# Token projection of an encoder block: q and k of two tiles by seven block products

**Profiler page.** How to read it: one execution, slowest core, us unless ns; L and a number is a source line. 1 busy time by engine, 2 the same in 40 slices (tenths; PEclk the granted TensorE clock), 3 DMA queues, 4 the chain that set the end, 5 groups by cost and what they waited for, 6 DMA issues and landing times. The chain is left out here.

```text
span 2635.8 us, 87195 instructions
## 1 busy us (share of the span) xinstructions
PE 2468.8 (94%) x36856; PEld 1548.2 (59%) x36857; DVE 1331.0 (50%) x2608; ACT 1039.9 (39%) x2084; POOL 831.6 (32%) x944
## 2 busy tenths in 40 slices
PE   7999999999999999688889898997899999999998
PEld 3444444444467777577778764554466666666665
DVE  2333344444699999466667636775322222222222
ACT  1111110000277777566666544444233333333333
POOL 0000033000100000566666614332344444444443
PEclk9999999999999999899999999997899999999999
DMA  4212220212512212111111106634599998889993
GB/s 149 60 60 60 60 68 32 80 48 70 160 30 82 78 23 96 37 39 45 42 45 47 49 12 198 200 128 176 167 325 310 344 310 299 302 305 370 307 324 81
DMA packets 227530, 370.17 MB, mean 140 GB/s; under 512 B 35201, under 2 KB 116609, under 8 KB 224610
## 3 DMA queue, kind: packets, MB, share of 16 engines
q1 hardware_dynamic: 213378, 328.72, 36.3%
q0 software_dynamic: 13920, 38.03, 6.0%
HBM read 296.17 MB, written 70.52 MB: 139 GB/s over the span
## 5 line engine op out<-in xcount | busy, mean ns | idle before, releaser
L2638 PE MATMUL gu_ps<-gate_up_,xT 128*32 128x256 f32 x6336 | 360.7, 379 | 6.7 <-issue 5.7
L353 PE MATMUL ps<-low,high 128*128 128x512 f32 x768 | 337.1, 596 | 2.5 <-issue 2.5
L2715 DVE STREAM_TRANSPOSE xT<-xg 128x256 f32<-128x256 f32 x145 | 95.5, 659 | 441.2 <-PE gu_ps L2638 434.1
L2693 ACT COPY y<-y_ps 32x256 f32<-32x256 f32 x576 | 210.1, 365 | 227.6 <-PE y_ps L2647 215.5
L2638 PEld LDWEIGHTS gu_ps<-gate_up_,xT 128*32 128x32 f32 x6336 | 211.3, 110 | 140.4 <-issue 12.7
L2647 PE MATMUL y_ps<-down_,hT 128*32 128x256 f32 x4608 | 275.7, 379 | 1.7 <-ACT y L2693 1.7
L2606 POOL DMA_INDIRECT out<-y,put x144 | 194.5, 1351 | 192.0 <-ACT y L2693 186.6
L353 PEld LDWEIGHTS ps<-low,high 128*128 128x128 f32 x768 | 144.4, 191 | 173.1 <-issue 173.1
L849 DVE TENSOR_TENSOR_SCAN h_all<-h_all 128x512 f32<-128x512 f32 x192 | 242.9, 1324 | 1.7 <-ACT h_all L807 1.5
L2598 POOL DMA_INDIRECT xg<-h,take x146 | 144.8, 991 | 251.6 <-DVE h L2729 228.4
L2647 PEld LDWEIGHTS y_ps<-down_,hT 128*32 128x32 f32 x4608 | 154.9, 110 | 95.7 <-ACT y L2693 2.2
(11 more groups left out here) (387 smaller groups left out, 4816.3 us busy)
## 6 DMA issues: line engine op xcount, KB each, us to landing
down_<-in_w_exp_down SPq DMA_DIRECT2D x128, 512.0 KB
gate_up_<-in_w_exp_gate SPq DMA_DIRECT2D x88, 512.0 KB
gate_up_<-in_w_exp_up SPq DMA_DIRECT2D x88, 512.0 KB
high<-in_w_exp_gate SPq DMA_DIRECT2D x40, 512.0 KB
high<-in_w_exp_up SPq DMA_DIRECT2D x40, 512.0 KB
pT<-low SPq DMA_DIRECT2D x13, 1024.0 KB, 3.9
rkv<-pT SPq DMA_DIRECT2D x96, 128.0 KB, 2.5
high<-in_x SPq DMA_DIRECT2D x16, 512.0 KB, 4.1
```

What stands on the lines that cost most here:

```text
L353: done = pe.matmul(qkv_ps[:, part, :], hT[:, s, k, :], w_sb[:, k, part * SBW:(part + 1) * SBW], start=(k == 0), stop=(k == KT - 1))
L2638: last = pe.matmul(gu_ps[QUARTERS[q], 0:2 * P].rearrange("t (x f) -> t x f", x=2), xT[:, k * ROWS:(k + 1) * ROWS], w_gu[s][:, k, :, q * P: ...
L2693: last = act.copy(y[j][:, q * 256:(q + 1) * 256], y_ps[QUARTERS[q], 0:256])
L2715: dve.transpose(xT[:, :].rearrange("p (k t) -> p k t", k=KT), xg[j][:, :].rearrange("t (p k) -> t k p", k=KT))
```

**Old kernel.**

- time, median of 3 runs: 2641.97 us (2637.13 to 2644.83)
- the profiled execution: 2637.86 us, its span 2635.8 us
- TensorE (PE) busy, whole span: 2468.8 us (94%)
- PE busy from 60 to 340 us (token stage): 280.00 of 280.00 us
- VectorE (DVE) busy from 60 to 340 us: 90.47 us
- ScalarE (ACT) busy from 60 to 340 us: 54.02 us
- GpSimd (POOL) busy from 60 to 340 us: 21.43 us
- granted TensorE clock from 60 to 340 us: 1.00 of full speed
- first product of the token stage, first of the next: 15.34 us, 373.59 us

**Task.**

```python
h = rms_norm(x, norm1_gain[l])
proj = h @ w_in[l]                       # (2048 x 1024) @ (1024 x 3264)
sb = proj[..., :SB_COLS]                 # SB_COLS = 1536: q, k, v of 512 columns each
q = rms_norm(sb[..., :SB_WIDTH].reshape(B, S, SB_HEADS, HEAD_DIM), sb_q_gain[l]).transpose(0, 2, 1, 3)
k = rms_norm(sb[..., SB_WIDTH:2 * SB_WIDTH].reshape(B, S, SB_HEADS, HEAD_DIM), sb_k_gain[l]).transpose(0, 2, 1, 3)
v = sb[..., 2 * SB_WIDTH:].reshape(B, S, SB_HEADS, HEAD_DIM).transpose(0, 2, 1, 3)
```

**Change tried.** The tiles are taken two at a time. With the rows of a pair as A (2 tiles x 2 halves of the inner dimension) and the weights as B (2 halves x q, k), q and k of the pair are made by seven products of half the inner dimension (four products of 128x128 by 128x512 each) in place of eight. VectorE makes four sums of the weights once; GpSimd makes four sums of the rows for each pair; VectorE puts the seven results together from three banks, where ScalarE copies out only the first. v is made as before, at the head of the pair, and for the last tile after the seven. VectorE writes the gained rows straight into `h_all`, and GpSimd's copy goes. The rows of tiles 0 and 1 are loaded ahead of the weights, and the weights come in the order v, k, q in two halves, with the rows of tiles 2 and 3 between k and q. q and k of both tiles are normalised after the seventh product and turned behind the v products of the next pair. The loops are written out. The tile `w_fourth` is shared with the next stage, as are two semaphores.

```diff
-        load(0, 0)
+        load(0)
         with nc.allow_non_contiguous_dma("a small vector, once"):
...
+        load(1)
+        load_w(2, 0, KT, wv_loaded)
+        load_w(1, 0, KT, wk_loaded)
+        for t in (2, 3):
+            sp.wait_ge(x_turned, t - 1)
+            load(t)
+        for half in range(2):
+            load_w(0, half * HALF_K, (half + 1) * HALF_K, wq_loaded[half])
...
     def on_gpsimd(pool):
...
-                pool.tensor_copy(h_all[:, :, bass.ds(t * P, P)], hT[:, s, :, :]).then_inc(h_kept, 1)
+        for p in range(TILE_PAIRS):
+            first, second = [[rows(2 * p + a, half) for half in range(2)] for a in range(2)]
+            pool.wait_ge(h_kept, 2 * p + 2)
+            if p >= 1:
+                pool.wait_ge(made, made_of(p - 1, P7))
+            pool.tensor_tensor(S1, second[0], second[1], ALU.add).then_inc(row_summed, 1)
+            pool.drain()
+            pool.tensor_tensor(S2, S1, first[0], ALU.subtract).then_inc(row_summed, 1)
+            pool.tensor_tensor(S3, first[0], second[0], ALU.subtract).then_inc(row_summed, 1)
+            pool.drain()
+            if p >= 1:
+                pool.wait_ge(made, made_of(p - 1, P3))
+            pool.tensor_tensor(S4, first[1], S2, ALU.subtract).then_inc(row_summed, 1)
...
     def on_vector(dve):
...
+        def one_pair(p):
+            t = 2 * p
+            to11, to12, to21, to22 = [qkv[:, s, a, :] for s in range(2) for a in range(2)]
+            early = 0 if p < TILE_PAIRS - 1 else 1
+            dve.wait_ge(copied, copied_of(p, 3 - early))
+            dve.wait_ge(made, made_of(p, P6 - early))
+            dve.tensor_tensor(to12, to11, BANK_B, ALU.add).then_inc(taken, 1)
+            dve.drain()
+            if t + 2 < NT:
+                keep_h(t + 2)
+            if p == 0:
+                scale_x(3)
+            dve.wait_ge(made, made_of(p, P7 - early))
+            dve.tensor_tensor(to21, to12, BANK_B, ALU.add).then_inc(taken, 1)
+            dve.tensor_tensor(to12, to12, BANK_C, ALU.add)
+            dve.drain()
+            dve.tensor_tensor(to22, to21, BANK_C, ALU.add).then_inc(taken, 1)
+            dve.wait_ge(made, made_of(p, P2 - early))
+            dve.tensor_tensor(to11, to11, BANK_A, ALU.add).then_inc(taken, 1)
+            if t + 3 < NT:
+                keep_h(t + 3)
+            if t + 4 < NT:
+                scale_x(t + 4)
+            dve.wait_ge(made, made_of(p, P3 - early))
+            dve.tensor_tensor(to12, to12, BANK_B, ALU.add).then_inc(taken, 1)
+            dve.drain()
+            square_qk(0)
+            dve.wait_ge(made, made_of(p, P4 - early))
+            dve.tensor_tensor(to21, to21, BANK_A, ALU.add).then_inc(taken, 1)
+            dve.drain()
+            square_qk(1)
+            norm_qk(t)
+            norm_qk(t + 1)
+            if t + 5 < NT:
+                scale_x(t + 5)
...
     def on_tensor(pe):
...
+        def one_pair(p):
+            t = 2 * p
+            last = p == TILE_PAIRS - 1
+            v_product(t)
+            if p >= 1:
+                turn_qk(pe, t - 2)
+            if not last:
+                v_product(t + 1)
+                if p >= 1:
+                    turn_qk(pe, t - 1)
...
+            block_products(BANK_A, rows(t, 0), lambda k: w_q[0][:, k, :])
+            if last:
+                turn_qk(pe, t - 1)
...
+            block_products(BANK_B, row_sums[:, 1, :, :], lambda k: T2[:, k, :])
+            if t + 2 < NT:
+                turn_x(t + 2)
+            block_products(BANK_C, row_sums[:, 0, :, :], lambda k: T1[:, k, :])
+            pe.wait_ge(taken, taken_of(p, 1))
+            block_products(BANK_B, row_sums[:, 2, :, :], lambda k: T3[:, k, :])
...
+            block_products(BANK_A, rows(t, 1), lambda k: w_q[1][:, k, :])
+            if t + 3 < NT:
+                turn_x(t + 3)
...
+            block_products(BANK_B, row_sums[:, 3, :, :], lambda k: w_k[1][:, k, :])
+            pe.wait_ge(taken, taken_of(p, 4))
+            block_products(BANK_A, rows(t + 1, 1), lambda k: T4[k])
+            if last:
+                v_product(t + 1)
+                turn_qk(pe, t)
```

More of the change, by code:

```diff
@@ L153, in project_tokens @@
     qkT = front.high[:, 9 * D:10 * D].rearrange("p (c t) -> p c t", t=P)
+    rkv_flat = rec.rkv[:, :, :, :, :].rearrange("p m a s t -> p (m a s t)")
+    SUM = HALF_K * SBW
+    w_q, w_k = [[w_sb[:, half * HALF_K:(half + 1) * HALF_K, a * SBW:(a + 1) * SBW] for half in range(2)] for a in range(2)]
+    T1 = w_k[0]
+    T2, T3 = [rkv_flat[:, j * SUM:(j + 1) * SUM].rearrange("p (k c) -> p k c", c=SBW) for j in range(2)]
+    T4 = [rkv_flat[:, 2 * SUM:2 * SUM + SBW], front.fourth[:, :], rec.lora[:, :, :].rearrange("p a t -> p (a t)"), rec.chunk_reset[:, :]]
     gain = sb("gain", [P, KT])
@@ L158, in project_tokens @@
     rstd = sb("rstd", [P, 1])
[L159 to L160 removed]
+    qk_sum = sb("qk_sum", [P, 2, 16])
+    qk_root = sb("qk_root", [P, 2, 16])
     qk_rstd = sb("qk_rstd", [P, 16])
@@ L164, in project_tokens @@
     xT_ps = front.ps[:, 0:2, :].rearrange("p b (k t) -> p (b k) t", t=P)
-    qkv_ps = front.ps[:, 2:5, :]
-    qkT_ps = front.ps[:, 5:7, :].rearrange("p b (c t) -> p (b c) t", t=P)
+    v_ps = front.ps[:, 2, :]
+    BANK_A, BANK_B, BANK_C = [front.ps[:, b, :] for b in (3, 4, 5)]
+    qkT_ps = front.ps[:, 6:8, :].rearrange("p b (c t) -> p (b c) t", t=P)
     consts = sem("p1_consts")
-    w_loaded = [sem(f"p1_w_loaded{part}") for part in range(3)]
+    wq_loaded = [sem(f"p1_wq_loaded{half}") for half in range(2)]
+    wk_loaded, wv_loaded = sem("p1_wk_loaded"), sem("p1_wv_loaded")
     x_loaded = [sem(f"p1_x_loaded{s}") for s in range(2)]
@@ L173, in project_tokens @@
     x_turned = sem("p1_x_turned")
-    h_ready = sem("p1_h_ready")
-    gains = sem("p1_gains")
-    h_kept, projected, qkv_copied = front.h_kept, front.projected, front.qkv_copied
+    gain_loaded = sem("p1_gain_loaded")
+    h_kept, made, copied, taken, row_summed = front.h_kept, front.projected, front.qkv_copied, front.taken, front.summed
     qk_summed = sem("p1_qk_summed")
@@ new lines, in project_tokens, with made_of, copied_of, taken_of @@
+    V0, V1, P1, P6, P5, P7, P2, P3, P4 = range(1, 10)
+    LAST_P1, LAST_V1 = 2, 9
+    WQ_AND_GAINS = 48
+    def made_of(p, n):
+        return 9 * p + n
+    def copied_of(p, n):
+        return 3 * p + n
+    def taken_of(p, n):
+        return 4 + 6 * p + n
+    def sums_of(p, n):
+        return 4 * p + n
+    assert made_of(TILE_PAIRS, 0) == front.TOKENS_MADE and copied_of(TILE_PAIRS, 0) == front.TOKENS_COPIED
+    assert taken_of(TILE_PAIRS, 0) == front.TOKENS_TAKEN and sums_of(TILE_PAIRS, 0) == front.TOKENS_SUMMED
@@ new lines, in rows, with load, load_w, store_v @@
+    def rows(t, half):
+        return h_all[:, half * HALF_K:(half + 1) * HALF_K, t * P:(t + 1) * P]
+    def on_sync(sp, first_weights):
+        def load(t):
+            sp.dma_start(x_t[:, t % 2, :], x[0, t * P:(t + 1) * P, :]).then_inc(x_loaded[t % 2], 16)
+        def load_w(part, first, last, loaded):
+            cols = slice(part * SBW, (part + 1) * SBW)
+            sp.dma_start(w_sb[:, first:last, cols], w_in[0, first * P:last * P, cols].rearrange("(k p) c -> p k c", p=P)).then_inc(loaded, 16)
+        def store_v(t):
+            sp.wait_ge(copied, copied_of(t // 2, 1 + t % 2))
+            sp.dma_start(v_dram[t * P + 1:(t + 1) * P + 1, :], qkv[:, t % 2, 2, :]).then_inc(stored, 16)
+        def store_qk(t):
+            sp.wait_ge(qkT_ready, t + 1)
+            sp.dma_start(qT_v[:, :, t * P:(t + 1) * P], qkT[:, 0:4, :]).then_inc(stored, 16)
+            sp.dma_start(kT_v[:, :, t * P:(t + 1) * P], qkT[:, 4:8, :]).then_inc(stored, 16)
+        load(0)
+        with nc.allow_non_contiguous_dma("a small vector, once"):
+            sp.dma_start(gain[:, :], norm1_gain[0, :].rearrange("(k p) -> p k", p=P)).then_inc(gain_loaded, 16)
+        load(1)
[6 more added lines that the diff above has]
+            load_w(0, half * HALF_K, (half + 1) * HALF_K, wq_loaded[half])
+        sp.dma_start(qk_gain[:, 0, :], sb_q_gain[0, :].partition_broadcast(P)).then_inc(wq_loaded[1], 16)
+        sp.dma_start(qk_gain[:, 1, :], sb_k_gain[0, :].partition_broadcast(P)).then_inc(wq_loaded[1], 16)
@@ L209, in on_sync @@
         sp.dma_start(v_dram[0:1, :], no_row[:, :]).then_inc(front.edged, 16)
[L210 to L215, removed]
+        for p in range(TILE_PAIRS - 1):
+            for t in (2 * p, 2 * p + 1):
+                store_v(t)
+                if p >= 1:
+                    store_qk(t - 2)
+            for t in (2 * p + 4, 2 * p + 5):
+                if t < NT:
+                    sp.wait_ge(x_turned, t - 1)
+                    load(t)
+        store_v(NT - 2)
+        store_qk(NT - 4)
+        store_qk(NT - 3)
+        sp.wait_ge(copied, copied_of(TILE_PAIRS - 1, 3))
+        sp.dma_start(v_dram[(NT - 1) * P + 1:NT * P + 1, :], qkv[:, 1, 2, :]).then_inc(stored, 16)
         for t in (NT - 2, NT - 1):
-            store(t, t % 2)
+            store_qk(t)
```

(208 more changed lines are left out.)

71 lines of the change are left out of this document (27 added, 44 removed).

**Forecast.** TensorE was taken to bound the kernel where the change acts. Products save 27.5 us, 0.9 and 0.8 us cancel, and 1 us is allowed for slips: 2642 - 26 = 2616 us, between 2609 and 2625.

**After the run.** Change in run time: -0.63%.

The changed kernel took 2626.11 us (median of 4 runs, 2623.90 to 2627.97) against 2643.40 us for the kernel before (4 runs, 2637.13 to 2646.91). The ratio is 0.9937, with a 95% interval of 0.9916 to 0.9958: 17.3 us, or 0.6%, faster. 2616 us was forecast, and the measured time lies just above the range of 2609 to 2625. The profiled execution took 2627.03 us.

What follows compares the result with a forecast made beforehand.

Steps and rivals of the forecast that it cites:

- Four products fewer per pair of tiles: Token stage, TensorE: 28 q and k products per pair instead of 32, over eight pairs 27.5 us less on the path.
- The wait of the second product of v for the copy of the first: Token stage, before the first turn of q: about 0.8 us added, cancelling the 0.9 us of the turn that leaves.
- VectorE's sums and norms fit beside TensorE: Token stage: nearly all added work hides; tightest, about 6.6 us against a v product of 6.87; 1 us allowed for slips.
- The rival: Token stage: VectorE's longer chain misses TensorE in every pair, 36 us over eight, ending at 2652 us; slower given 0.04.
- The slow start stays: Start of the token stage: products still begin slowly, 32 records taking 16.28 us against 13.9 later.
- the sum of 26: Token stage: 27.5 us from fewer products, with 0.9 and 0.8 us cancelling and 1 us allowed for slips.
- The handover loses nothing: From token stage to next stage: VectorE's sums for the next stage begin no later than before.
- So 26 us should pass through to the end.: Whole kernel: the token stage's 26 us gain reaches the end, 2642 - 26 = 2616 us.

**Why the prediction was wrong.**

**The main cause.** The change makes the token projection 29.3 us shorter: the next stage begins at 344.26 us instead of 373.59. But about 12 us are lost again 1,200 us later, in the stage of the output projection, which no line of the diff touches and which took 281.9 us instead of 269.9 in the profiled executions. TensorE's program has another length, so the 16 KB blocks in which its instructions are fetched end elsewhere, and in that stage the fetches fell among the stores of the normalised rows. A fetch took about 0.9 us, and in the second to the fifth pair of tiles one store each ended 1.6 to 2.1 us later than the same store before; that both used one DMA engine is inferred from the packets and not shown. The load of the next rows of x waits for that store; VectorE waited 13.3 us for rows instead of 5.2, TensorE 14.3 us for VectorE instead of 6.4, and after two of these waits its granted clock fell to 1.2 GHz for 3.4 us each. Two runs show it from two sides. With 112 unused instructions hidden in TensorE's program in the stage behind the token projection, which move the fetches and left the arrival at the output projection where it was (1576.9 us against 1576.0), the changed kernel took 2615.9 us instead of 2626.1, and the stage 272.0 us. With four buffers instead of two for the rows of x, so that late stores hold no load, it took 2611.8 us, though stores were still late. The same four buffers gave the kernel before at most 0.2% (ratio 0.9993, 0.9979 to 1.0007), so they are no gain of their own: they let the gain of the token stage through, 27.3 us between the two kernels that have them.

Point by point:

- *Four products fewer per pair of tiles, 27.5 us in all.* Right: a pair took 41.34 us instead of 44.70, 3.36 us less, and eight of these are 26.9 us. The wait of the second product of v for the copy of the first, put at 0.8 us, was 0.68.
- *VectorE's sums and norms fit beside TensorE, with 1 us for slips.* Right: TensorE waited 0.1 us for them in 15 turns. GpSimd's row sums took 1.3 to 2.0 us each and held nobody up. The rival, 4.5 us of new waits in every pair, didn't happen.
- *The slow start stays.* Wrong, in the good direction: the first product began at 13.90 us instead of 15.34, since the first tile was normalised without waiting for the gains of q and k, and the slow first products cost 1.1 us (8.13 us for what later takes 7.03) where they had cost 2.4. Two turns had run ahead of them instead of one. With that the token stage gave 29.3 us, 3.3 more than the sum of 26: luck, without which the total would have lain further above the range.
- *The handover loses nothing.* Right for the next stage: its seven-product part began at 372.61 us instead of 401.93, again 29.3 us earlier.
- *"So 26 us should pass through to the end."* This is the step that failed. The only reason given was that the next stage's sums begin no later; that all stages behind it would keep their length was taken for granted, and a loss there was put at nothing. In fact the output projection lost 12 us as told above. A further 5.3 us were lost in the time mixing in the two profiled executions (540.3 us instead of 535.0).

The 5.3 us of the time mixing stay open. The changed kernel with the hidden instructions also took 540.3 us there, the one with four buffers 535.3, and the one with 112 instructions at its start 535.6; the four profiled executions of the kernel before and its variants took 534.6 to 535.7. The two versions with 112 added instructions fetch at the same places of this stage's program, so these places alone don't explain the difference. All are single executions, and none of the experiments isolates a cause. The medians differ by 17.3 us, which is 29.3 less 12.0, but the spread of some 5 us to either side in the runs of before forbids reading that to the microsecond. Nor was the reverse of the main effect had in full size: the same hidden instructions in the kernel before made its stage about 2.5 us longer (272.4 us) and its time no longer by any measurable amount. So the fetches explain about 10 of the 12 us that the changed kernel lost in this stage; they don't cost as much wherever they fall among stores. In the changed kernel they hit pair after pair: a pair stretched by the waits took 32.8 to 33.3 us, about the time between two fetches (32.4 to 39.7 us, most of them 32 to 34), so that the fetch stayed at the same place, 9.0, 9.7 and 9.9 us behind the first store, for three pairs running. That this repetition is what makes the loss large is argued from the times and not tested.

**What to carry to other kernels.**

When a saving in one stage doesn't arrive at the end, cut both traces into stages and compare their lengths before doubting the saving: here an untouched stage was 12 us longer. A load that must wait for a store of the same round is a weak point, since one late store delays the whole round; one more pair of buffers brought this stage from 281.9 to 270.5 us with late stores still there. And a change in the number of instructions can move the instruction fetches of all that follows, so a difference of half a per cent between two versions can be an accident of that, as here between the changed kernel with and without the hidden instructions (2615.9 against 2626.1 us); unused instructions hidden behind long products are a cheap test for it.

**What was not expected of the hardware.**

- An instruction fetch of 16,384 bytes took 0.88 to 1.32 us in the output projection of the two kernels, and four 512 KB stores of the changed kernel that met one ended 1.6 to 2.1 us later than the same stores before. No run here shows whether the two shared a DMA engine, or why the store loses more than the fetch takes.
- An unused semaphore increment on TensorE took 0.15 us where nothing ran (112 of them ahead of the first turn moved it from 7.83 to 18.81 us), and nothing measurable between products of 0.86 us: the stage with 112 of them took 691.7 us against 691.4 without.
- Of three waits of TensorE of 2.1 to 2.3 us in the output projection of the changed kernel, two were followed by 3.4 us each at 1.2 GHz, so that they cost more than themselves.
